# The first tap of ten four-tap convolutions on ScalarE instead of VectorE

**Trace summary.** One profiled execution on the slowest core, in us unless ns is written; L12 is line 12 of the kernel. 1 busy time (PEld: TensorE's weight loads), 2 busy tenths in 40 slices (PEclk: granted clock), 3 DMA queues, 4 the chain that ended last, 5 costly groups with the idle time before them and its releaser, 6 DMA issues.

```text
span 510.9 us, 6362 instructions; the slowest of 8 cores (498.5 to 510.9 us)
## 1 busy us (share of the span) xinstructions
PE 449.6 (88%) x2134; PEld 307.3 (60%) x2134; DVE 286.3 (56%) x590; ACT 236.3 (46%) x408; POOL 252.7 (49%) x228
## 2 busy tenths in 40 slices
PE   4997959989979997878987999989999999998780
PEld 3575847858856676657866888434535554545440
DVE  1385999996535725565569423211233654666971
ACT  2745656855434284454332343224247345435741
POOL 1544937844333335457457752100077777757630
PEclk9999979989979999999998899999999999999997
DMA  7456931220023532422114321599999999999500
GB/s 203 103 169 185 302 84 41 83 82 1 1 83 119 170 103 68 160 83 83 42 53 155 82 83 53 148 315 327 286 289 289 290 287 289 282 315 350 205 0 24
DMA packets 67127, 80.30 MB, mean 157 GB/s; under 512 B 5454, under 2 KB 46341, under 8 KB 67095
## 3 DMA queue, kind: packets, MB, share of 16 engines
q1 hardware_dynamic: 66209, 77.14, 50.5%
q0 software_dynamic: 800, 2.74, 1.4%
q10 hardware_dynamic: 86, 0.03, 0.0%
HBM read 77.09 MB, written 2.80 MB: 156 GB/s over the span
## 4 chain that ended last, share of the span: by engine, by line
PE 46%; DVE 25%; DMA 8%; issue 7%; ACT 7%; SPq 3%; POOL 2%; DVEq 0%; ACTq 0%
PE pg L814 31%; PE pm L814 11%; DVE t_kvT L1293 5%; DMA t_raw<-in_w_in_dram 4%; DMA t_more_raw<-in_w_out_dram 3%; DVE t_WL L1241 2%; DVE t_more_WL L1241 2%; ACT L1722 2%; DVE t_kvT L1288 1%; SPq L799 1%; DVE t_uv L1337 1%; ACT t_WH L1722 1%; PE pm L1056 1%; ACT t_more_WH L1722 1%; DVE t_pre_m L1279 1%
## 5 line engine op out<-in xcount | busy, mean ns | idle before, releaser
L2106 POOL TENSOR_TENSOR t_WL<-t_raw,t_WH 128x512 fp32r<-128x512 f32 (+2 forms) x57 | 102.3, 1806 | 126.5 <-ACT t_WH L1722 126.4
L1722 ACT ACTIVATE t_WH<-t_raw 128x512 fp32r<-128x512 f32 (+2 forms) x59 | 46.4, 806 | 38.1 <-DMA t_raw<-in_w_in_dram 16.0
L814 PE MATMUL pm<-t_tmp 128*128 128x128 f32 x344 | 53.5, 283 | 5.5 <-ACT t_tmp L1722 3.4
L814 PEld LDWEIGHTS pm<-t_tmp 128*128 128x128 f32 x344 | 48.4, 196 | 14.7 <-issue 7.4
L814 PE MATMUL pg<-t_XH,t_WH 128*128 128x512 f32 (+1 forms) x120 | 52.5, 438 | 0.8 <-issue 0.8
L1722 ACT ACTIVATE t_tmp<-pm 128x512 f32<-128x512 f32 (+1 forms) x52 | 27.4, 530 | 53.9 <-PE pm L1056 36.6
L814 PE MATMUL pg<-t_XH,t_WL 128*128 128x512 f32 (+1 forms) x120 | 48.1, 401 | 0.0
L814 PE MATMUL pg<-t_XL,t_WH 128*128 128x512 f32 (+1 forms) x120 | 47.9, 399 | 0.0
L2213 POOL TENSOR_TENSOR t_tmp<-t_tmp,t_lev 128x256 f32<-128x256 f32 x40 | 30.6, 774 | 23.8 <-PE pm L1056 10.5
L1722 ACT ACT_TABLE_LOAD x27 | 34.6, 1283 | 1.9 <-PEq L2317 1.4
L814 PE MATMUL pg<-t_WH,t_XH 128*128 128x512 f32 x64 | 29.2, 456 | 5.6 <-DVE t_Kn L1256 3.2
(11 more groups left out here) (364 smaller groups left out, 1020.8 us busy)
## 6 DMA issues: line engine op xcount, KB each, us to landing
t_raw<-in_w_in_dram SPq DMA_DIRECT2D x28, 512.0 KB, 3.8
t_raw<-in_w_up_dram SPq DMA_DIRECT2D x32, 256.0 KB, 7.1
t_more_raw<-in_w_up_dram SPq DMA_DIRECT2D x32, 256.0 KB, 6.7
t_last_raw<-in_w_up_dram SPq DMA_DIRECT2D x24, 256.0 KB, 7.3
t_raw<-in_w_k_dram SPq DMA_DIRECT2D x8, 512.0 KB, 4.6
t_raw<-in_w_v_dram SPq DMA_DIRECT2D x8, 512.0 KB, 4.0
t_last_raw<-in_w_down_dram SPq DMA_DIRECT2D x8, 512.0 KB, 8.9
t_raw<-in_w_down_dram SPq DMA_DIRECT2D x8, 512.0 KB, 8.5
```

What stands on the lines that cost most here:

```text
L814: return pe.matmul(out, lhsT, rhs, start=start, stop=stop)
L1722: return act.activation(out, in_, fn, **kw)
L2106: q = pool.tensor_tensor(low_of(n)[:, m], buffer(n)[:, m], high_of(n)[:, m].bitcast(F32), ALU.subtract)
```

**Old kernel.**

| | us |
|---|---|
| time, median of three runs | 514.64 (514.32 to 516.26) |
| span of the profiled execution, slowest core (core 7) | 510.9 |
| spans of the eight cores | 498.5 to 510.9 |
| PE busy | 449.6 (88%) |
| DVE busy | 286.3 (56%) |
| ACT busy | 236.3 (46%) |
| POOL busy | 252.7 (49%) |
| DVE busy from 90 to 110 us | 19.24 of 20.00 |
| PE busy from 60 to 75 us | 9.78 of 15.00 |

**Task.**

```python
def causal_dwconv(x, prev, w):
    width, length = w.shape[0], x.shape[1]
    xp = jnp.concatenate([prev.astype(x.dtype), x], axis=1)
    y = xp[:, 0:length] * w[0]
    for j in range(1, width):
        y = y + xp[:, j:j + length] * w[j]
    return y, xp[:, length:]

qkv, a_conv_new = causal_dwconv(a_qkv, a_conv_prev, a_conv_w)
qkv = jax.nn.silu(qkv)
xb, b_conv_new = causal_dwconv(b_x, b_conv_prev, b_conv_w)
xb = (xb + b_conv_b).astype(f32)
```

**Change tried.** For the k, v and b_x blocks, ScalarE waits for the state add and computes the first tap (with the bias for b_x), as part of its `post`. VectorE waits for that step and goes on with the second tap. The two `pre_m` buffers are taken in the same turn by both engines.

```diff
--- before.py
+++ after.py
@@ -603,7 +603,8 @@
 
         after_dve = {"up": [x + str(j) for x in ("gate", "val") for j in range(3)] + ["prod", "lo"]}
         for kind in ("k", "v", "b_x"):
-            after_dve[kind] = ["evac", "state", "tail"] + [f"tap{j}" for j in range(4)]
+            after_dve[kind] = ["evac", "state", "tail"] + [f"tap{j}" for j in range(1, 4)]
+        tap0_act = Steps(sem("tap0_act"), [(G_OF[o], ["tap0"]) for o in OUTS if o[0] in ("k", "v", "b_x")])
         tap_dve = Steps(sem("tap_dve"), [(0, [f"tap{j}" for j in range(4)])])
         for kind in ("gates", "c_f", "c_i", "w_q", "bg_cq", "z", "c_g"):
             after_dve[kind] = ["evac"]
@@ -1271,10 +1272,10 @@
                 if kind in BLOCK_OF:
                     blk = BLOCK_OF[kind] + i
                     past, tail = par[:, COL["a_st"] + blk:COL["a_st"] + blk + 25:12], tails[:, blk - 4:blk + 13:8]
-                    wcol, bias, acc = [COL["a_w"] + 12 * j + blk for j in range(4)], None, kvT[:, blk - 4, :]
+                    wcol, acc = [COL["a_w"] + 12 * j + blk for j in range(4)], kvT[:, blk - 4, :]
                 else:
                     past, tail = par[:, COL["b_st"] + i:COL["b_st"] + i + 5:2], tails[:, 24 + i:24 + i + 5:2]
-                    wcol, bias, acc = [COL["b_w"] + 2 * j + i for j in range(4)], col("b_b", i), xbT[:, i, :]
+                    wcol, acc = [COL["b_w"] + 2 * j + i for j in range(4)], xbT[:, i, :]
                 settle(post_dve)
                 v.tensor_tensor(pre[:, PRE:PRE + L], ps, R[:], ALU.mult).then_inc(*post_dve.did(g, "evac"))
                 settle(post_dve)
@@ -1283,13 +1284,10 @@
                 v.tensor_tensor(before, before, past, ALU.add).then_inc(*post_dve.did(g, "state"))
                 v.tensor_copy(tail, pre[:, L:L + PRE]).then_inc(*post_dve.did(g, "tail"))
                 settle(post_dve)
-                w0 = par[:, wcol[0]:wcol[0] + 1]
-                if bias is None:
-                    v.tensor_scalar(acc, pre[:, 0:L], w0, None, ALU.mult).then_inc(*post_dve.did(g, "tap0"))
-                else:
-                    v.tensor_scalar(acc, pre[:, 0:L], w0, bias, ALU.mult, ALU.add).then_inc(*post_dve.did(g, "tap0"))
+                v.wait_ge(*tap0_act.at(g, "tap0"))
                 for j in range(1, 4):
-                    settle(post_dve)
+                    if j > 1:
+                        settle(post_dve)
                     v.scalar_tensor_tensor(acc, pre[:, j:j + L], par[:, wcol[j]:wcol[j] + 1], acc, ALU.mult,
                                            ALU.add).then_inc(*post_dve.did(g, f"tap{j}"))
 
@@ -1796,6 +1794,14 @@
 
             def post(g):
                 kind, i = OUTS[g]
+                if kind in ("k", "v", "b_x"):
+                    pre = pre_m[:, tap0_act.made % 2, :]
+                    act.wait_ge(*post_dve.at(g, "state"))
+                    if kind == "b_x":
+                        f(xbT[:, i, :], pre[:, 0:L], ACT.Identity, scale=col("b_w", i), bias=col("b_b", i)).then_inc(*tap0_act.did(g, "tap0"))
+                    else:
+                        blk = BLOCK_OF[kind] + i
+                        f(kvT[:, blk - 4, :], pre[:, 0:L], ACT.Copy, scale=col("a_w", blk)).then_inc(*tap0_act.did(g, "tap0"))
                 if kind == "c_f":
                     act.wait_ge(*post_dve.at(g, "evac"))
                     f(ckT[:, i, :], ckT[:, i, :], ACT.Sigmoid).then_inc(*post_act.did(g, "sig"))
```

**After the run.** The kernel now needs 2.1% more time.

The kernel became slower: 524.95 us median of six runs (523.78 to 528.06) against 514.62 us for the kernel before, also of six; the ratio is 1.0212, 95% interval [1.0183, 1.0242], about 10.9 us. Medians are over all runs of a kernel, while ratios and their intervals leave out the few runs in which a whole die ran slower, and a loss in us is here the ratio applied to the median of the kernel before (the two medians themselves differ by 10.3 us). The profiled execution took 528.06 us, the longest of the six, and its slowest core (core 2) spans 526.3 us. The trace of the kernel before spans 510.9 us, so the two traces stand 15.4 us apart, some 5 us more than the two medians.

What follows compares the result with a forecast made beforehand. It took the chain of waits between about 28 and 110 us to run mostly through VectorE; 5 us of TensorE delay less about 2 us recovered by VectorE gave plus 3 us: 517.6 us, range 513.2 to 522.

Steps and rivals of the forecast that it cites:

- ScalarE's tap holds back a memory eviction: Third k block's tap precedes the fourth transposed-memory eviction: 59.28 to about 69.2 us; TensorE 3.5 us later, 5 with other holds.
- The b_x blocks: Counted among the ten changed convolutions between about 28 and 110 us; no separate delay was forecast for them.
- the hand-over: At each changed block VectorE's second tap waits for ScalarE's first: 0.92 us exchanged for about 0.5 us.
- VectorE, with fewer taps and fewer collisions with GpSimd, recovers about 2 us: Before the stage ends, VectorE makes up about 2 us of TensorE's 5 us delay, leaving plus 3 us.
- A gain of at most 3 us if ScalarE stands ready: In the convolutions, exchanging 0.92 for about 0.5 us gains at most 3 us if ScalarE is ready each time.
- 0.5 us per block for the wait: VectorE's wait before the second tap: a 0.63 us ScalarE pass, of which only the 0.16 us tail copy is covered.
- The loss is carried to the end: After the stage, the net plus 3 us is carried on to the end by the dependent stages.

**Why the prediction was wrong in size.**

The prediction was 517.6 us with a range up to 522; the time was 524.95 us. The direction was forecast, and the part of the cause that it named is real, but it covers about half of the loss. Its sum was 5 us of delay on TensorE less 2 us that VectorE recovers. The traces show 5.6 us of delay by the first k block, where the sum had nothing, 5.5 us more from the first to the second v block, and no recovery.

The main cause: the new tap stands at a place in ScalarE's in-order program where it waits behind, and holds up, work that other engines need. With all ten taps on ScalarE and only their place in its program changed, the time went from 524.95 us (ratio 1.0212, +10.9 us) back to 516.04 us (ratio 1.0013, interval 0.9984 to 1.0042). With no tap moved and only ScalarE's new waits put in, the kernel before lost 5.6 us (519.95 us, ratio 1.0109).

- *ScalarE's tap holds back a memory eviction, TensorE loses 3.5 us there and about 2 us at another eviction and the key squares, 5 us in all by the third v block.* Right in mechanism, and close in size: with no tap moved and only the new waits put in, TensorE's stops at the memory transposes came to 7.8 us instead of 5.2 in the median core and a new one at the squares to 3.4 us, 6.0 us together, and the time rose by 5.6 us. Single shares were off: the eviction cost 2.6 us, less than 3.5, and the squares more than the rest was estimated at. The sum also left out the clock: behind each stop TensorE ran for a while at a granted clock of 0.50, in the kernel after for 23 matmuls of the projections instead of 10.5, an estimated 2.5 us.
- *The b_x blocks.* This is the step that failed. The prediction counted ten blocks as changed, but priced the hand-over from the eight k and v blocks and let ScalarE be late only at the later ones. At the b_x blocks ScalarE's program has a weight split ahead of the tap, and that split waits for a transfer: in the kernel before ScalarE stood idle there until 32.93 and 42.91 us, while the b_x inputs were ready at about 30 and 36.5 us. VectorE, which had not waited there before, then stood 8.5 us at two blocks, its six other b_x taps ran beside GpSimd and took 8.6 us instead of 4.5, and the first k block came 5.6 us late in the median core. With the b_x taps alone on ScalarE the kernel took 517.78 us, ratio 1.0061, +3.1 us. The wait could be read in the trace before, as an idle time of ScalarE that cost nothing there.
- *VectorE, with fewer taps and fewer collisions with GpSimd, recovers about 2 us.* This did not come. The remaining k and v taps did get quicker (1307 to 1107 ns in the mean), but in the later v blocks TensorE's delay stood in front: from the first to the second v block VectorE's evictions are 10.5 us apart, where they were 5.0, and VectorE was busy 12.60 us of the 20 from 90 to 110 us, where it had been 19.24.
- *A gain of at most 3 us if ScalarE stands ready.* Too high. With the taps at better places in ScalarE's program VectorE still stood 9.5 us for it at ten blocks, which is what the ten first taps had taken on VectorE, and the time did not fall. The prediction set 0.5 us per block for the wait; measured in the kernel after it was 0.78 to 0.87 us where ScalarE came at once, because ScalarE's pass with a per-channel factor takes 0.72 us and not the 0.63 us of the SiLU that it was priced by.
- *The loss is carried to the end.* Right: +8.5 us at the end of the stage, +11.5 us at the first residual add, +12.6 us at the last scaling, between two traces that stand further apart than the medians.

What stays open: the taps of k and v alone cost 4.0 us and those of b_x alone 3.1 us, 7.1 us together, while the whole change cost 10.9 us. The intervals of the three ratios (each about 0.3% to either side) cover only part of the difference. The traces do not settle it: at the normalisation of the keys the two parts are 3.0 and 5.8 us late, and that is already the 8.5 us of the whole change. Where the rest arises is not shown.

**What to carry to other kernels.**

Before work is moved to an engine with idle time, look at what the engine waits for during that idle time and in which order: an in-order engine that stands at a transfer is not free. Then look at what stands behind the new instruction's wait, since every later result of that engine becomes as late as the producer of the moved work. The exchange itself is worth only the time that leaves the busy engine less the wait for the other's whole pass, here 9.5 us for 9.5 us.

**What the runs showed of the hardware.**

A wait of ScalarE holds everything behind it, even work that is ready: with the waits alone, an eviction of 0.47 us stood 8.53 us. The Trainium skill says so in "PSUM — Partial Sum Buffer", section "Engine vs sequencer instructions": the queue of ScalarE is strictly first in, first out. The trace agrees.

A tiny VectorE instruction can take as long as GpSimd's instruction beside it. In the kernel after, the state add of 128x3 elements took 0.16 to 0.17 us at most blocks, and at the second k block this (VectorE's timeline, then GpSimd's):

```profile
57.33 2.31 DVE L1284 TENSOR_TENSOR t_pre_m<-t_pre_m,t_par 128x3 f32<-128x3 f32 x1
```

```profile
57.23 2.39 POOL L2112 TENSOR_TENSOR t_WL<-t_raw,t_WH 128x1024 fp32r<-128x1024 f32 x1 [5.39 <-ACT t_WH L1720]
```

It ended as GpSimd's instruction ended. The Trainium skill states in "SBUF — State Buffer", section "SBUF: two separate sides", that a VectorE instruction with two inputs in SBUF and a GpSimd instruction that reads SBUF share a port pair, and that one of them blocks for the other's whole length; the 2.31 us agree. Since ScalarE waits for just this state add, the collision now delays ScalarE too: its tap of that block began at 59.67 us.
